# Masked scores of the scan on the array's column halves, in a hybrid RWKV-7 and attention trunk

## The chip, the cores and the metric

The kernel runs on all 8 cores of one Trainium2 chip, one program with each core's own rows. The metric is the device time of the slowest core, in microseconds (us). TensorE makes all matrix products. A product has a stationary operand, whose columns become the output's partitions, and a moving operand, whose columns become the output's columns; the contraction runs over the partitions of both. VectorE (DVE), ScalarE (ACT) and GpSimd (POOL) do the elementwise work, SyncE (SP) issues most transfers.

## The reference

Two request groups (a prompt of 2048 rows, and 8 sequences of 16 new rows) go through two layers. Layer 0 mixes tokens with an RWKV-7 recurrence over a 64 x 64 state per head, 16 heads:

```python
def step(S, inp):
    r_t, w_t, k_t, v_t, kk_t, a_t = inp
    sa = jnp.einsum('bhvk,bhk->bhv', S, -kk_t)
    S = (S * w_t[:, :, None, :] + sa[..., None] * (kk_t * a_t)[:, :, None, :]
         + v_t[..., None] * k_t[:, :, None, :])
    return S, jnp.einsum('bhvk,bhk->bhv', S, r_t)
```

Layer 1 is windowed attention. Each layer ends in a projection, a layer norm and a gated embedding. Outputs are the rows of both groups, the last row and state of layer 0, and the shared keys and values.

## The kernel before

The program is a row of phases: a1 and a2 make the projections and the decayed factors of layer 0, a3 (`phase_a3`) is the scan, then the output projection, attention and its output projection. The change is in the scan alone.

The scan does not step row by row. A tile is 128 rows; there are T = 16 prompt tiles and one tile with the sample rows, 17 in all. In a tile, the recurrence of a head is a triangular system over its 128 rows. Two matrices of 128 x 128 per head come from the factors `fac_a`, `fac_sb` (the b factor) and `fac_k`, each [64 channels of a head, 128 rows], two heads on top of each other on the 128 partitions:

- slot i = 0: `fac_a` stationary, `fac_sb` moving; the mask clears what is above the diagonal of one orientation,
- slot i = 1: `fac_k` stationary, `fac_a` moving; the mask clears the other side.

`scores(t, q)` (line 1393 on) makes both for the four heads 4q to 4q+3 of tile t. `e` picks the head of a pair, and with it the partitions 0 to 63 or 64 to 127 and the PSUM bank `psc[e]`; `k` picks one of two pairs, `i` the slot. So a call is 8 matmuls, on line 1408, and fills both banks with 4 x 128 columns each. VectorE's `take_scores` (line 1760) multiplies each bank by the masks while it copies it into `sc`; GpSimd (1709) subtracts the identity, ScalarE (1617) makes the float16 copy `na`, VectorE (1767, 1774) the first blocks of `tu`.

The inverse of the system is then built in six levels. In `level`, TensorE makes `pm` = `na` x `tu` for two groups of 8 heads (line 1428), VectorE masks it into `mp` (1797), TensorE makes the level's products `pm`, `pu` (1438, 1440), and ScalarE turns them back into `tu` (1625). After the levels, `correct` makes a residual and a correction (1455, 1456, 1468), which VectorE adds into `ufin` (1811).

Between these stages TensorE has four places a level, 24 in all, to fill with other work, and `plan` puts it there by a fixed table: the blocks of scores of the next tile in places 2, 6, 10 and 14 (3, 7, 11 and 15 where the tile before is one of the last four, which are computed in full), the previous tile's `sa` (1525) and `p` (1545) products, and, for tiles 0 to 12, the value projection in 16 units (1559 to 1561). In the places 2, 6, 10, 14 the block stands after the level products of group 0 and ahead of those of group 1. The units run in this order on TensorE's queue whatever waits.

A block of scores waits for the transfers of its factors, and for VectorE to have taken the block before out of the same banks (`sc_taken`). Tile 0's four blocks come before the first step; for them alone TensorE first waits for `zeroed`, the clear of `st_prompt` by VectorE (1890), which shares no data with them. VectorE's next works there are three copies into `mp` (1892) and the first `take_scores`, which waits for all copies, ScalarE's three (1696) too.

Of the kernel before, what the change touches and what calls it, by code (L numbers as in the profile page):

```python
# [38 lines left out]
P = 128  # L39
# [4 lines left out]
HD = 64  # L44
# [17 lines left out]
def wait(eng, sem, value):  # L62

    if value > 0:
        eng.wait_ge(sem, value)
# [1077 lines left out]
def phase_a3(nc, m, io, out_sems, arena, wv, wv_low, place, w_out, mu, signals, old, early):  # L1143
# [13 lines left out]
    with ExitStack() as ctx:  # L1157
# [9 lines left out]
        fac_k, fac_a, fac_sb = early.fac_k, [early.fac_a0, early.fac_a1], early.fac_sb  # L1167
# [38 lines left out]
        bank = lambda name: ctx.enter_context(nc.psum_tensor("a3_" + name, [P, 512], F32))  # L1206
        psc, pm, pu, pch = ([bank(f"{n}{i}") for i in range(2)] for n in ("psc", "pm", "pu", "pch"))
# [8 lines left out]
        zeroed, mp_set = sem("zeroed"), sem("mp_set")  # L1216
# [177 lines left out]
        def _(pe):  # L1394
            def scores(t, q):

                if q == 0:
                    pe.wait_ge(fac_loaded[t % 2], 16 * (t // 2 + 1))
                    pe.wait_ge(scored_loaded, 32 * (t + 1))

                    wait(pe, cor_ready, (t - 1) * 4)
                wait(pe, sc_taken, t * NB + 2 * q)
                for k in range(2):
                    j = 2 * q + k
                    for i, (left, right) in enumerate(((fac_a[t % 2], fac_sb), (fac_k, fac_a[t % 2]))):
                        for e in range(2):
                            half = slice(e * HD, (e + 1) * HD)
                            last = nc.tensor.matmul(psc[e][:, (i * 2 + k) * P:(i * 2 + k + 1) * P], left[half, j, :],  # L1408
                                                    right[half, j, :], start=True, stop=True)
                last.then_inc(sc_filled, 1)  # L1410

            def level(t, l, fill):
# [152 lines left out]
            def plan(t):  # L1565


                slots = [[] for _ in range(len(LEVELS) * FILLS)]

                def spread(units, first, end):  # L1570
                    for i, unit in enumerate(units):
                        slots[first + i * (end - first) // len(units)].append(unit)

                def links(part):
                    return [(chain, t - 1, part, j) for j in range(0, NB, 2 if part == "rs" else 1)]

                if t > 0 and full(t - 1):
                    for part, at in (("rs", FULL_RS), ("sa", FULL_SA), ("o", FULL_O), ("p", FULL_P)):
                        spread(links(part), *at)
                elif t > 0:  # L1580
                    spread(links("sa"), *SA_SLOTS)
                    spread(links("p"), *P_SLOTS)
                if t < T:
                    for q in range(QUADS):
                        slots[FULL_SCORES[q] if t > 0 and full(t - 1) else SCORE_SLOTS[q]].append((scores, t + 1, q))
                if t < PRE:
                    spread([(values, t, h, j) for h in range(2) for j in range(NB)], *V_SLOTS)
                return [slots[i * FILLS:(i + 1) * FILLS] for i in range(len(LEVELS))]
# [14 lines left out]
                if t < TILES:  # L1603
                    correct(t, lambda q: run([(chain, t, "x", j) for j in (range(2 * q, 2 * q + 4) if q % 2 == 0 else ())]))

            pe.wait_ge(zeroed, 1)
            for q in range(QUADS):
                scores(0, q)
            for t in range(TILES + 1):
# [139 lines left out]
        def _(dve):  # L1749
# [138 lines left out]
                    finish_y(dve, nc.vector, FULL)  # L1888

            nc.vector.memset(st_prompt[:, :, :], 0.0).then_inc(zeroed, 1)  # L1890
            for i in range(3):
                nc.vector.tensor_copy(mp[i][:, :, :], m["ident"].unsqueeze(1).to_broadcast([P, NH, P])).then_inc(mp_set, 1)

# [11 lines left out]
class Uses:  # L1905
# [8 lines left out]
    def bank(self, t, what):  # L1914
        return self.before(t, what) % 2
# [986 lines left out]
```

## Time and profile before

| | us |
|---|---|
| median of 3 runs | 1778.74 |
| the runs | 1771.37 to 1785.82 |
| span of the profiled execution, slowest core | 1773.7 |
| spans of its eight cores | 1750.1 to 1773.7 |
| TensorE busy, matmul | 1492.5 (84%) |
| VectorE busy | 1109.0 (63%) |
| ScalarE busy | 866.5 (49%) |
| GpSimd busy | 416.4 (23%) |

Of the profiled execution the page gives the span, 1773.7 us from first to last instruction, as its own time; it is 5.0 us below the median of the runs. Busy time counts an engine's instruction records. The records of matmuls are pipelined: each is longer than its share of the array, so the spacing of starts, not a record's length, is what a matmul costs. A float32 matmul of the program is two records. "64*128" after a matmul is the stationary tile (contraction rows * columns), "64x128" the moving operand (partitions x columns).

### The profile page before, as it was taken

Reading aid. Unit: us, or ns where it says so; the run is one execution under the profiler, and the core shown is the slowest. Engines: PE = TensorE matmul, PEld = TensorE weight load, DVE = VectorE, ACT = ScalarE, POOL = GpSimd, SP = SyncE. Lnnn points to the kernel's source line nnn. Section 1 sums busy time; section 2 is a strip of 40 time slices with the busy share of each in tenths; the row PEclk is TensorE's granted clock in tenths of the full one; section 3 lists DMA queues with packets and bytes.
Section 4 is the critical chain, followed back from the end, with each engine's and each line's share of the span. In section 5 each row is a group of like instructions: output and inputs, shape, how many; then the busy total and the mean of one; then the engine's idle time right before and its main releaser. Section 6 shows DMA issues by size and latency. Waiting matters only on the chain. (4 is left out here: it accounts for less than half of the span.)

```text
span 1773.7 us, 42150 instructions; the slowest of 8 cores (1750.1 to 1773.7 us)
## 1 busy us (share of the span) xinstructions
PE 1492.5 (84%) x17640; PEld 1099.0 (62%) x17640; DVE 1109.0 (63%) x1970; ACT 866.5 (49%) x1707; POOL 416.4 (23%) x311
## 2 busy tenths in 40 slices
PE   5999999998397699999999999987775799588777
PEld 4666666566255477777777777776664456466545
DVE  6878888767574666666666666666535433346442
ACT  5777777565442345444445444444312324445433
POOL 1111111101252433343333333224310123100021
PEclk8999999999599799999999999999875899699789
DMA  7354434476754232222222322234225810732241
GB/s 203 119 185 149 149 144 152 153 244 202 244 179 144 78 92 74 73 74 74 75 83 74 86 85 74 73 103 144 98 89 184 255 54 37 224 98 84 78 155 42
DMA packets 133285, 218.46 MB, mean 123 GB/s; under 512 B 53740, under 2 KB 55564, under 8 KB 133096
## 3 DMA queue, kind: packets, MB, share of 16 engines
q1 hardware_dynamic: 133096, 215.76, 38.6%
q8 instruction: 140, 2.29, 0.5%
q14 instruction: 49, 0.40, 0.1%
HBM read 153.85 MB, written 61.88 MB: 122 GB/s over the span
## 5 line engine op out<-in xcount | busy, mean ns | idle before, releaser
L1625 ACT CAST a_tu<-a_pm 128x512 f16<-128x512 f32 x198 | 116.2, 587 | 245.0 <-PE a_pu L1440 245.0
L1797 DVE TENSOR_TENSOR a_mp<-a_pm,masks 128x512 f16<-128x512 f32 x198 | 133.4, 684 | 73.8 <-PE a_pm L1428 73.6
L1709 POOL TENSOR_TENSOR a_sc<-a_sc,masks 128x512 f32<-128x512 f32 x68 | 99.4, 1463 | 228.6 <-DVE a_sc L1760 228.5
L835 PE MATMUL a_pk<-a_wk,a_mix_high 128*128 128x512 f32 x256 | 147.2, 575 | 0.0
L673 POOL TENSOR_TENSOR a_rn<-a_clip,a_minus_half 128x8 f32<-128x8 f32 x34 | 55.7, 1637 | 384.8 <-DVE a_clip L737 384.8
L1760 DVE TENSOR_TENSOR a_sc<-a_psc,masks 128x512 f32<-128x512 f32 x136 | 87.5, 685 | 83.9 <-PE a_psc L1408 79.9
L1438 PE MATMUL a_pm<-a_tu,a_mp 128*128 128x64 f16 x1584 | 121.2, 194 | 9.5 <-DVE a_mp L1797 9.4
L1440 PE MATMUL a_pu<-a_mp,a_tu 128*128 128x64 f16 x1584 | 120.5, 193 | 0.0
L1625 ACT CAST a_tu<-a_pu 128x512 f16<-128x512 f32 x198 | 117.8, 595 | 0.0
L1438 PEld LDWEIGHTS a_pm<-a_tu,a_mp 128*128 128x128 f16 x1584 | 105.0, 98 | 18.2 <-DVE a_mp L1797 11.0
L1559 PE MATMUL a_pch<-wv,a_mix_high 128*128 128x512 f32 x208 | 103.8, 499 | 7.6 <-issue 7.0
L1440 PEld LDWEIGHTS a_pu<-a_mp,a_tu 128*128 128x128 f16 x1584 | 101.9, 98 | 12.3 <-issue 0.3
L1428 PE MATMUL a_pm<-a_tu,a_na 128*128 128x64 f16 x1584 | 80.0, 194 | 25.3 <-ACT a_tu L1625 17.4
L836 PE MATMUL a_pk<-a_wk,a_mix_low 128*128 128x512 f32 x256 | 100.8, 394 | 0.0
L837 PE MATMUL a_pk<-a_wk_low,a_mix_rough 128*128 128x512 bf16 x256 | 100.5, 393 | 0.0
L1428 PEld LDWEIGHTS a_pm<-a_tu,a_na 128*128 128x128 f16 x1584 | 65.1, 98 | 42.3 <-ACT a_tu L1625 19.9
L1957 POOL TENSOR_TENSOR out_z<-out_z,out_par 128x1024 f32<-128x1024 f32 x7 | 16.6, 2365 | 303.0 <-DVE out_z L1952 303.0
L1811 DVE TENSOR_TENSOR a_ufin<-a_psc,a_tu 128x512 f32<-128x512 f32 x68 | 43.8, 686 | 62.9 <-PE a_psc L1468 62.9
L1560 PE MATMUL a_pch<-wv,a_mix_low 128*128 128x512 f32 x208 | 82.5, 397 | 0.0
L1561 PE MATMUL a_pch<-wv_low,a_mix_rough 128*128 128x512 bf16 x208 | 81.6, 392 | 0.0
L1717 POOL TENSOR_TENSOR a_n_low<-a_sc,a_na 128x512 f16<-128x512 f32 x68 | 77.4, 1170 | 16.3 <-PE a_pm L1456 16.3
L1408 PE MATMUL a_psc<-early_fac_sb,early_fac_a 64*128 64x128 f32 x544 | 63.5, 310 | 14.8 <-DVE a_st L1890 7.2
(429 smaller groups left out, 4306.9 us busy)
## 6 DMA issues: line engine op xcount, KB each, us to landing
factors<-a_stage SPq DMA_DIRECT2D x110, 256.0 KB, 2.3
a_wr<-in_a_w_in SPq DMA_DIRECT2D x8, 2048.0 KB, 10.0
a_xs<-in_x_tiles SPq DMA_DIRECT2D x20, 516.0 KB, 4.4
tok_k<-a_kh SPq DMA_DIRECT2D x34, 256.0 KB, 3.3
tok_b<-a_bh SPq DMA_DIRECT2D x34, 256.0 KB, 3.6
early_fac_a<-factors SPq DMA_DIRECT2D x17, 512.0 KB, 4.4
early_fac_sb<-factors SPq DMA_DIRECT2D x17, 512.0 KB, 4.3
early_fac_k<-factors SPq DMA_DIRECT2D x17, 512.0 KB, 5.3
```

Of the source, the lines that this page charges most:

```text
L835: nc.tensor.matmul(out, high[:, j, :], w_high[:, j, cols], start=(j == 0), stop=False)
L836: nc.tensor.matmul(out, low[:, j, :], w_high[:, j, cols], start=False, stop=False)
L837: last = nc.tensor.matmul(out, rough[:, j, :], w_low[:, j, cols], start=False, stop=(j == n - 1))
L1428: last = nc.tensor.matmul(pm[g][:, i * HD:(i + 1) * HD].rearrange("p (n c) -> p n c", c=b), na[t % 2][:, h, :], half_cols(tu_t[:, h, 1, :] ...
L1438: nc.tensor.matmul(pm[g][:, cols].rearrange("p (n c) -> p n c", c=b), mp[l][:, h, :], half_cols(tu_t[:, h, 0, :], b, 0), start=True, stop= ...
L1440: last = nc.tensor.matmul(pu[g][:, cols].rearrange("p (n c) -> p n c", c=b), tu_t[:, h, 0, :], half_cols(mp[l][:, h, :], b, 1), start=True ...
L1559: nc.tensor.matmul(out, mix_high[:, j, :], wv[:, j, cols], start=(j == 0), stop=False)
L1560: nc.tensor.matmul(out, mix_low[:, j, :], wv[:, j, cols], start=False, stop=False)
L1625: last = nc.scalar.copy(half_cols(tu[t % 2][:, group[g], i, :], b, i), src)
L1709: nc.gpsimd.tensor_tensor(a, a, m["ident"].unsqueeze(1).to_broadcast([P, 4, P]), ALU.subtract).then_inc(nega_ready, 1)
L1760: nc.vector.tensor_tensor(sc[:, 0:2 + t % 2:1 + t % 2, 4 * q + e:4 * q + 4:2, :], psc[e][:, :].rearrange("p (i k c) -> p i k c", i=2, k=2) ...
L1797: nc.vector.tensor_tensor(half_cols(mp[l][:, group[g], :], b, 1), pm[g][:, :].rearrange("p (h n c) -> p h n c", h=HH, c=b), mask, ALU.mult ...
```

## The change

Of the slot i = 0 the mask clears one quarter of every 128 x 128 matrix (stationary columns 0 to 63 against moving columns 64 to 127), of slot i = 1 the opposite one. Each matmul is cut in two by its stationary columns, 64 to either column half of the array. One of the two has all 128 moving columns, the other only the 64 that the mask does not clear. The quarters that are no longer written are multiplied by zeros of the mask; the two banks are cleared once at the start, so that what is there is a number.

```diff
@@ scores(t, q) @@
                 wait(pe, sc_taken, t * NB + 2 * q)
+                lower, upper = (fac_a[t % 2], fac_sb), (fac_k, fac_a[t % 2])
+                first, second, both = slice(0, HD), slice(HD, P), slice(0, P)
                 for k in range(2):
                     j = 2 * q + k
-                    for i, (left, right) in enumerate(((fac_a[t % 2], fac_sb), (fac_k, fac_a[t % 2]))):
+                    for i, (left, right), out_rows, out_cols in ((0, lower, second, both), (0, lower, first, first),
+                                                                 (1, upper, first, both), (1, upper, second, second)):
+                        at = (i * 2 + k) * P
                         for e in range(2):
                             half = slice(e * HD, (e + 1) * HD)
-                            last = nc.tensor.matmul(psc[e][:, (i * 2 + k) * P:(i * 2 + k + 1) * P], left[half, j, :],
-                                                    right[half, j, :], start=True, stop=True)
+                            last = nc.tensor.matmul(psc[e][out_rows, at + out_cols.start:at + out_cols.stop], left[half, j, out_rows],
+                                                    right[half, j, out_cols], start=True, stop=True)
                 last.then_inc(sc_filled, 1)
@@ TensorE, before the first block @@
-            pe.wait_ge(zeroed, 1)
+            pe.wait_ge(zeroed, 3)
@@ VectorE, at the start of the scan @@
             nc.vector.memset(st_prompt[:, :, :], 0.0).then_inc(zeroed, 1)
+            for bank in psc:
+                nc.vector.memset(bank[:, :], 0.0).then_inc(zeroed, 1)
```

TensorE, in place 2 of step 0: the first block of tile 1's scores, with the last level product of group 0 ahead of it and the first of group 1 behind (`a_pm`, `a_pu` are the level's banks, `a_psc` the score banks, numbers are buffers; the output's partitions x its columns; "x2" are the two heads `e`). Before:

```order
L1440 MATMUL a_pu<-a_mp_7751,a_tu_7749 128x64
L1408 MATMUL a_psc<-early_fac_sb,early_fac_a_60 128x128 x2
L1408 MATMUL a_psc<-early_fac_a_60,early_fac_k 128x128 x2
L1408 MATMUL a_psc<-early_fac_sb,early_fac_a_60 128x128 x2
L1408 MATMUL a_psc<-early_fac_a_60,early_fac_k 128x128 x2
L1438 MATMUL a_pm<-a_tu_7749,a_mp_7751 128x64
```

Now:

```order
L1444 MATMUL a_pu<-a_mp_7751,a_tu_7749 128x64
L1412 MATMUL a_psc<-early_fac_sb,early_fac_a_60 64x128 x2
L1412 MATMUL a_psc<-early_fac_sb,early_fac_a_60 64x64 x2
L1412 MATMUL a_psc<-early_fac_a_60,early_fac_k 64x128 x2
L1412 MATMUL a_psc<-early_fac_a_60,early_fac_k 64x64 x2
L1412 MATMUL a_psc<-early_fac_sb,early_fac_a_60 64x128 x2
L1412 MATMUL a_psc<-early_fac_sb,early_fac_a_60 64x64 x2
L1412 MATMUL a_psc<-early_fac_a_60,early_fac_k 64x128 x2
L1412 MATMUL a_psc<-early_fac_a_60,early_fac_k 64x64 x2
L1442 MATMUL a_pm<-a_tu_7749,a_mp_7751 128x64
```

8 matmuls became 16, and per pair of heads the column halves follow each other as second (128 columns), first (64), first (128), second (64). The neighbours are the same, here and in all other places.

VectorE, from its entry into the scan to the first masking. Before:

```order
L1748 UNCONDITIONAL_BRANCH
L1890 MEMSET a_st 128x512
L1892 CAST a_mp_7751<-masks 128x2048
L1892 CAST a_mp_7752<-masks 128x2048
L1892 CAST a_mp_7753<-masks 128x2048
L1760 TENSOR_TENSOR a_sc<-a_psc,masks 128x2x2x128 x8
```

Now:

```order
L1752 UNCONDITIONAL_BRANCH
L1894 MEMSET a_st 128x512
L1896 MEMSET a_psc 128x512 x2
L1898 CAST a_mp_7751<-masks 128x2048
L1898 CAST a_mp_7752<-masks 128x2048
L1898 CAST a_mp_7753<-masks 128x2048
L1764 TENSOR_TENSOR a_sc<-a_psc,masks 128x2x2x128 x8
```

The two clears stand ahead of the copies and of everything else that VectorE does in the scan; TensorE's first block waits for both.

## Rows read from the trace of the kernel before

**Rows 1.** The page: TensorE's busy time; in 40 slices, its busy tenths and granted clock.

```profile
PE 1492.5 (84%) x17640; PEld 1099.0 (62%) x17640; DVE 1109.0 (63%) x1970; ACT 866.5 (49%) x1707; POOL 416.4 (23%) x311
...
PE   5999999998397699999999999987775799588777
...
PEclk8999999999599799999999999999875899699789
```

**Rows 2.** One step: length; busy us of PE, PEld, DVE, ACT, POOL; clock; DMA.

```profile
682.65:723.78 41.13, 38.43 (x676) 30.10 (x673) 27.82 (x49) 19.88 (x37) 14.57 (x10) 1.00 0.29 79
```

**Rows 3.** TensorE's waits from 640 to 1150 us: total, times, longest.

```profile
PE a_pm L1428 <- ACT a_tu L1625: 12.1, 13, 0.9
PE a_pch L1525 <- DVE a_ufin L1811: 11.9, 12, 1.0
PE a_pch L1559 <- issue: 7.0, 12, 0.6
```

**Rows 4.** The scores' line, slot 0's matmul records: ns min/median/max, first and last start.

```profile
L1408 PE MATMUL a_psc<-early_fac_sb,early_fac_a x544: 272/272/579, 575.4 to 1249.4; 64*128 64x128 f32 x182
```

**Rows 5.** Timeline of TensorE, one block of scores: start, us to the last end.

```profile
908.19 0.49 PE L1408 MATMUL a_psc<-early_fac_sb,early_fac_a 64*128 64x128 f32 x4
908.51 0.39 PE L1408 MATMUL a_psc<-early_fac_a,early_fac_k 64*128 64x128 f32 x4
908.74 0.39 PE L1408 MATMUL a_psc<-early_fac_sb,early_fac_a 64*128 64x128 f32 x4
908.96 0.39 PE L1408 MATMUL a_psc<-early_fac_a,early_fac_k 64*128 64x128 f32 x4
909.28 0.50 PE L1559 MATMUL a_pch<-wv,a_mix_high 128*128 128x512 f32 x1
```

**Rows 6.** Timeline of TensorE, the state product and the `sa` products.

```profile
922.64 2.00 PE L1476 MATMUL a_pch<-a_st,early_fac_a 64*128 64x64 f32 x32
...
929.16 1.15 PE L1525 MATMUL a_pch<-a_xs,a_ufin 128*64 128x64 f32 x32 [1.00 <-DVE a_ufin L1811]
```

**Rows 7.** Timeline of TensorE, 512 moving columns, and products on four column quarters.

```profile
329.04 4.20 PE L230 MATMUL a_pr<-a_wr,a_mix_r 128*128 128x512 f32 x9
...
425.35 0.40 PE L212 MATMUL a_pk<-a_wk,a_mix_k 128*16 128x128 f32 x8
425.57 0.24 PE L212 MATMUL a_pk<-a_wk_low,a_mix_rough 128*16 128x128 bf16 x4
425.62 0.40 PE L212 MATMUL a_pk<-a_wk,a_mix_k 128*16 128x128 f32 x8
```

**Rows 8.** Timeline around that block: ScalarE's turn of group 0, TensorE's next use.

```profile
908.77 0.59 ACT L1625 CAST a_tu<-a_pu 128x512 f16<-128x512 f32 x1
...
911.34 0.40 PE L1428 MATMUL a_pm<-a_tu,a_na 128*128 128x64 f16 x8
```

**Rows 9.** Timeline in step 14, behind the block that starts at 1173.40.

```profile
1174.67 1.29 DVE L1760 TENSOR_TENSOR a_sc<-a_psc,masks 128x512 f32<-128x512 f32 x2 [0.45 <-issue]
...
1175.87 1.28 DVE L1797 TENSOR_TENSOR a_mp<-a_pm,masks 128x512 f16<-128x512 f32 x2
...
1176.61 0.20 PE L1438 MATMUL a_pm<-a_tu,a_mp 128*128 128x64 f16 x1 [0.27 <-DVE a_mp L1797]
```

**Rows 10.** Timeline at the entry into the scan, tile 0's first blocks.

```profile
574.74 5.50 ACT L1696 CAST a_mp<-masks 128x2048 f16<-128x2048 f32 x3 [5.39 <-PEq L899]
574.90 0.48 DVE L1890 MEMSET a_st<- 128x512 f32 x1 [4.23 <-PEq L899]
...
576.03 0.64 PE L1408 MATMUL a_psc<-early_fac_a,early_fac_k 64*128 64x128 f32 x4
...
576.46 0.64 PE L1408 MATMUL a_psc<-early_fac_sb,early_fac_a 64*128 64x128 f32 x4
...
580.27 1.29 DVE L1760 TENSOR_TENSOR a_sc<-a_psc,masks 128x512 f32<-128x512 f32 x2 [1.54 <-ACT a_mp L1696]
...
581.61 0.80 PE L1408 MATMUL a_psc<-early_fac_sb,early_fac_a 64*128 64x128 f32 x4 [4.09 <-DVE a_sc L1760]
```

## The prediction

> **What bounds the kernel now.** I began with the page. TensorE has work in 84% of the span, and in slices 15 to 26 it reads 9 tenths or more throughout, at a granted clock of 9 tenths or more [rows 1]. These slices are the scan. Its slice-digits say busy, not bound, so I took one step of the scan by itself (the stretch from one tile's first block of scores to the next one's): 41.13 us, with 38.43 us of matmul records, 27.82 of VectorE and 19.88 of ScalarE [rows 2]. The reader is to see that no other engine comes near TensorE, and that 2.7 us of a step are idle on it. The view of waits for some twelve such steps says where: 12.1 us for ScalarE's turning of `tu`, 11.9 us for `ufin`, 7.0 us at the first value block [rows 3]. So a step is TensorE's own list of work, plus about 2.6 us of waits that come once per step. Work taken off that list shortens the step, unless it only lengthens one of those waits.
>
> **What a block of scores costs.** The timeline of TensorE shows one block (one call of `scores`, four heads). It is 8 matmuls in the program and 16 in the trace: each float32 matmul is two records, and slot i = 0 alone, half of them, has 544: 17 tiles x 4 blocks x 8 [rows 4]. The block starts at 908.19 and the next work at 909.28, so it occupies 1.09 us. Its groups of 4 records start at 908.51, 908.74 and 908.96, 0.225 us apart [rows 5]. A group is the two records of the head on partitions 0 to 63 and the two of the head on 64 to 127. The two heads use different row halves of the array and run side by side, so I speak of pairs: two pairs in 0.225 us is 0.1125 us a pair, 8 pairs are 0.90 us, and 0.19 us of the 1.09 are entry and drain. To its last end the block takes 1.16 us, of which 0.26 is then fixed.
>
> What sets 0.1125 us, the 128 stationary columns or the 128 moving ones? Two neighbours answer. `state_product` has the same 64 x 128 stationary tile but only 64 moving columns: 32 records, 16 pairs, in 2.00 us; less 0.26 that is 0.109 us a pair. Halving the moving columns saved nothing, so the stationary columns cost that much by themselves. The `sa` products have 64 stationary columns, in alternating column halves, and 64 moving: 16 pairs in 1.15 us, less 0.26 is 0.056 us a pair [rows 6]. And a float32 record with 512 moving columns needs 4.20 us for nine, less its tail about 0.45 each, a quarter of which is 0.11 for 128 columns [rows 7]. So on one tile of the array a record costs about the larger of two prices, each 0.11 us per 128 columns: stationary and moving. Under the change the stationary price halves, while the moving price of 128 columns stays.
>
> **The change, part by part.** (1) Each old matmul (128 stationary, 128 moving) becomes two: 64 stationary with 128 moving, and 64 stationary with 64 moving. A block becomes 16 matmuls, 32 records, 16 pairs: 8 pairs with 128 moving columns and 8 with 64. Half of each kind lies in either column half. If the column halves run side by side, each has 4 x 0.1125 + 4 x 0.058 = 0.68 us of work, where 0.058 is the 0.056 of [rows 6] rounded to the warm spacing. Against 0.90 that saves 0.22 us a block. (2) There are 32 weight loads and 32 matmuls in that time, a record every 0.021 us. The densest stream in the trace is the 16-column products of the sample rows: 12 records from 425.35 to 425.62, 0.023 each, on four column quarters at once [rows 7]. If the engine can take records no faster than this, the block is 32 x 0.023 = 0.73 us and the saving 0.17. I take 0.20, between the two ends. Those same rows show what the change needs. In program order a quarter's two float32 records are adjacent and the next quarter's follow. Yet eight of them, each with 128 moving columns, take 0.22 us, as if all four quarters began at once; had each waited for its forerunner's start, the eight would take four times 0.11 us.
>
> The Trainium skill, page "TensorE: Matmul & The Clock Gate", Part 3, says of overlap that a weight load overlaps running matmuls only where the row group differs. By that rule the column halves would gain nothing from each other, which is rival B. The trace disagrees for column halves of full height: 0.056 us a pair for `sa`, whose two tiles share all rows.
>
> (3) Who benefits. In steps 0 to 12 the block stands between the two groups' level products. ScalarE's `tu` for group 0 ends at 909.36 and is wanted at 911.34 [rows 8], so TensorE never meets it 0.2 us sooner. Group 1's products come after the block and so do their ScalarE turn, the next level's wait and the 0.9 us wait of [rows 3], all of which move with it. The 1.0 us for `ufin` is in the correction, which has no scores in it. In steps 13 to 15 there is less filler, and VectorE's order carries the block: its end releases the masking at 1174.67, then the level's mask at 1175.87, and TensorE waits 0.27 us for that at 1176.61 [rows 9]. There the block is on the path too. So all 64 blocks of tiles 1 to 16 count in full: 64 x 0.20 = 12.8 us. (4) Tile 0 has four blocks before the first step, at the lower clock (1.2 GHz): groups 0.43 us apart instead of 0.225. The first is hidden, as its scores are only taken at 580.27, after ScalarE's copies. The other three are exposed, since TensorE waits for VectorE at 581.61 [rows 10]. Twice 0.20 is 0.4 us each, 1.2 to 1.3 us. (5) The two clears of the score banks stand on VectorE behind the clear of the state, for which TensorE's first block waits. A clear of 128 x 512 in SBUF took 0.48 us; one in PSUM is not in the trace, and the 0.65 of a masking pass over a score bank (two in 1.29) is my upper end. So TensorE starts 1.0 to 1.3 us later. VectorE's own slack before 580.27 is 1.54 us and ScalarE's copies end at 580.24 [rows 10], so it costs nothing; without that cover it would be 1.0 to 1.3 us, once. (6) The masks' reads by VectorE are unchanged, 1.29 us a block.
>
> Sum: 12.8 + 1.3 = 14 us less (12 to 15.4 with the ends of the block's price). The profiled execution spans 1773.7 us and would span 1759.6; this span is 5.0 us below the median of the runs, 1778.7, which becomes **1765 us**.
>
> **Rivals.** *A, program order.* The new matmuls run side by side only within a group of equal tiles: none starts before an earlier one. Per pair of heads, 128-column records start at 0 and 0.11 in one column half, the 64-column ones at 0.11 and 0.17 in the other, then 0.23 and 0.34, then 0.34 and 0.40: 0.455 us against 0.45 now. Nothing is won: 1779. The Trainium skill, same page and part, says that matmuls are monotone in start and end; that would be this case. Against it stand the eight records in 0.22 us of [rows 7]. For it: no stretch mixes long and short records on four tiles. 15%.
> *B, the column halves do not overlap when the rows are split too.* The trace has row halves side by side and column halves side by side, never both; the four 64 x 64 tiles are new. The block then is 8 x 0.1125 + 8 x 0.058 = 1.36 us instead of 0.90: 64 x 0.46 + 3 x 0.9 = 32 us more, 1811. The point from which it decides: the halves could overlap for 0.68 us, and once they overlap for less than 0.46 of that, the block is longer than now. 16%.
> *C, capped.* TensorE takes these records no faster than one in 0.025 us, a little slower than the densest stream of [rows 7]. The block is 32 x 0.025 = 0.80 us and saves 0.10: 64 x 0.10 + 3 x 0.2 = 7 us less, 1772. For it: twice the instructions for the same columns. 12%. The Trainium skill, same page, Part 1, has just such a floor, about 25 ns from start to start; the 0.023 us of [rows 7] lies below it.
> *D, more than the sum.* If the entry of a block (0.19 us) shrinks as well, by 0.08 or so, since a smaller tile has a shorter first load, the saving is 0.28 a block: 19 us less, 1760. 12%.
> My forecast keeps 45%.
>
> **How the numbers follow.** A comparison of this kernel can tell about 1% (18 us) from no change. The forecast lies within that, and so do A and C. Faster by over 1% comes from D and from the upper edge of the forecast (0.12 + 0.10): 22%. Slower by over 1% is B, with 2% for what I don't see: 18%. The rest, 60%, is within 1%. The range: low end 1755, D with the runs' own spread (they lie 7 us to either side of their median); high end 1784, A with a little of it. B, at 1811, is left out.
>
> **What would show it.** The block from first start to next work: 0.87 to 0.92 us (forecast), 1.09 (A), about 1.55 (B). Starts of the 64-column records beside those of the 128-column ones, some 7 ns apart, show that four tiles run. A step of 40.3 us instead of 41.13. The waits of [rows 3] unchanged. The first masking still about 5.4 us after VectorE's first clear. If a step shortens by less than four times what a block does, the path was not TensorE's list, and my reading of [rows 2, 3] is wrong.

## The result: 0.5% and 0.9% faster, within what was forecast

Timed side by side, the changed kernel takes 1771.2 us (median of 22 runs), the kernel before 1778.2 (22 runs); the ratio is 0.9951, 95% interval [0.9934, 0.9969]. (In some runs the cores of one die get a lower clock and take some per cent longer; the medians hold them, the ratios leave them out.) A second look at the same kernel (below, `again`) gave 1762.8 us and 0.9906 [0.9869, 0.9943]. The forecast was 1765 with a range of 1755 to 1784. Its path to that number misses in several places, though, and they nearly cancel. This section shows them in the profile after. First the page, as in [rows 1]:

```profile
PE 1482.0 (84%) x18728; PEld 1090.8 (62%) x18728; DVE 1109.8 (63%) x1972; ACT 866.5 (49%) x1707; POOL 416.1 (24%) x311
...
PE   5899999998496599999999999886766699598688
...
PEclk8999999999698699999999999988875799699889
```

There are 1088 more matmul records (68 blocks, 16 more in each), in 10.5 us less busy time. One block of scores, TensorE's timeline, to be read against [rows 5]:

```profile
816.35 0.44 PE L1412 MATMUL a_psc<-early_fac_sb,early_fac_a 64*64 64x128 f32 x8
816.53 0.39 PE L1412 MATMUL a_psc<-early_fac_a,early_fac_k 64*64 64x128 f32 x8
816.73 0.39 PE L1412 MATMUL a_psc<-early_fac_sb,early_fac_a 64*64 64x128 f32 x8
816.86 0.39 PE L1412 MATMUL a_psc<-early_fac_a,early_fac_k 64*64 64x128 f32 x8
817.18 0.51 PE L1563 MATMUL a_pch<-wv,a_mix_high 128*128 128x512 f32 x1
```

From 816.35 to the next work at 817.18 is 0.83 us, where it was 1.09: 0.26 less, not 0.20. The records of the four 64 x 64 tiles start 7 ns apart (645.330, .337, .344, .350 in one block). Over a step (length, busy us of PE, PEld, DVE, ACT, POOL, clock, DMA share, GB/s) that is:

```profile
845.59:885.65 40.06, 37.37 (x740) 29.21 (x737) 27.71 (x49) 19.83 (x37) 14.56 (x10) 1.00 0.28 81
```

It was 41.13 in [rows 2]. The shortest step of any core is 40.03 (before 41.10): 1.07 less, four times 0.26. TensorE's waits from 640 to 1150 us (total, times, longest), against [rows 3]:

```profile
PE a_pm L1432 <- ACT a_tu L1629: 14.5, 16, 0.9
PE a_pch L1529 <- DVE a_ufin L1815: 11.8, 12, 1.0
PE a_pch L1563 <- issue: 7.0, 12, 0.6
...
PE a_psc L1412 <- issue: 1.9, 2, 1.1
```

The three old waits keep their 0.9, 1.0 and 0.6 us. (The first has 16 instead of 13 because the fixed window cuts the shorter steps elsewhere: in steps 1 to 12 nearly every core has 24 of these waits and 13.4 us of them, before and after, one of 0.93 and one of 0.19 a step.) The last line is new: twice, in the middle of a block, TensorE waited for nothing that the profile shows. The entry, against [rows 10]:

```profile
575.36 0.48 DVE L1894 MEMSET a_st<- 128x512 f32 x1 [4.11 <-PEq L899]
575.95 1.03 DVE L1896 MEMSET a_psc<- 128x512 f32 x2
...
577.03 0.69 PE L1412 MATMUL a_psc<-early_fac_sb,early_fac_a 64*64 64x128 f32 x8 [8.26 <-DVE a_psc L1896]
...
580.73 1.29 DVE L1764 TENSOR_TENSOR a_sc<-a_psc,masks 128x512 f32<-128x512 f32 x2 [0.36 <-ACT a_mp L1700]
```

The two clears took 1.03 us (the bounds were 1.0 to 1.3). VectorE's slack of 1.54 us shrank to 0.36 and the first masking starts 5.37 us after the first clear, as before: they cost nothing.

Now the sum. With 1.07 for each of steps 1 to 12, the same for steps 13 to 15 and 2.1 us at the entry (eight blocks) it would be 18 us. The table adds up the traces by stretch, as means over the eight cores (the scan begins with VectorE's first clear; a step k runs from VectorE's first `ufin` of a tile to that of the next):

| us | before | changed | again | 0.26 a block would give |
|---|---|---|---|---|
| ahead of the scan (unchanged code) | 570.1 | 574.8 | 571.3 | 0 |
| entry and step 0 | 61.2 | 59.7 | 59.5 | -2.1 |
| steps 1 to 12 | 495.8 | 486.3 | 485.2 | -12.8 |
| steps 13 to 16 | 184.0 | 189.4 | 186.1 | -3.2 |
| step 17 | 52.4 | 52.3 | 52.1 | 0 |
| behind the scan (unchanged code) | 397.7 | 393.5 | 393.0 | 0 |
| whole | 1761.2 | 1755.9 | 1747.1 | -18 |

Four things need a cause. Steps 1 to 12 give 9.5 and 10.6 instead of 12.8; steps 13 to 16 get longer; the unchanged code behind the scan gets 4 us shorter; and the first look's code ahead of the scan takes 4.7 us longer. The last has nothing to do with the change. The granted clock of the first look's cores read 0.81 for 31.1 us of that stretch, in the mean; before and in the second look it never did. The same stretch of core 7, first changed, then before (length; busy PE, PEld, DVE, ACT, POOL; clock; DMA):

```profile
370.50:385.00 14.50, 14.50 (x47) 8.15 (x46) 7.58 (x14) 6.60 (x12) 1.64 (x1) 0.81 0.57 193
```

```profile
370.50:385.00 14.50, 14.50 (x80) 10.14 (x79) 9.34 (x17) 7.23 (x17) 1.64 (x1) 1.00 0.81 273
```

Of the experiments below, those whose traces hold 20 to 48 us at 0.81 there reach the scan at 571.2 to 575.6, and those that hold none at 570.2 to 572.2 (one, before +256, at 574.5).

### The profile page after: what moved, and what is told of

It is laid out like the page before. It is cut to its first block and busy times, and to the rows that moved or that the text cites. A ratio compares the mean times of both kernels' runs of the same rounds, so it can differ in the third digit from the quotient of the medians.

```text
span 1769.6 us, 44328 instructions; the slowest of 8 cores (1738.7 to 1769.6 us)
## 1 busy us (share of the span) xinstructions
PE 1482.0 (84%) x18728; PEld 1090.8 (62%) x18728; DVE 1109.8 (63%) x1972; ACT 866.5 (49%) x1707; POOL 416.1 (24%) x311
## 5 line engine op out<-in xcount | busy, mean ns | idle before, releaser
L1442 PEld LDWEIGHTS a_pm<-a_tu,a_mp 128*128 128x128 f16 x1584 | 107.6, 99 | 16.4 <-DVE a_mp L1801 9.5
L1432 PE MATMUL a_pm<-a_tu,a_na 128*128 128x64 f16 x1584 | 80.9, 195 | 25.1 <-ACT a_tu L1629 17.2
L1721 POOL TENSOR_TENSOR a_n_low<-a_sc,a_na 128x512 f16<-128x512 f32 x68 | 77.5, 1171 | 16.3 <-PE a_pm L1460 16.3
L1634 ACT ACTIVATE a_xs<-a_pch 128x512 f32<-128x512 f32 x34 | 18.4, 594 | 117.0 <-PE a_pch L1487 117.0
```

Source lines behind the costliest of these rows:

```text
L1432: last = nc.tensor.matmul(pm[g][:, i * HD:(i + 1) * HD].rearrange("p (n c) -> p n c", c=b), na[t % 2][:, h, :], half_cols(tu_t[:, h, 1, :] ...
L1442: nc.tensor.matmul(pm[g][:, cols].rearrange("p (n c) -> p n c", c=b), mp[l][:, h, :], half_cols(tu_t[:, h, 0, :], b, 0), start=True, stop= ...
```

## The experiments

The theories: **F**, the longer stream of TensorE's instructions costs something where a piece of it is fetched from memory; **L**, the last steps are set by transfers and VectorE and give back what TensorE wins; **C**, with less matmul work TensorE is granted less clock; chance.

### The same kernel again

No edit.

> The changed kernel once more, beside the next three on the same chip. In its first trace a block of scores fell from 1.09 to 0.83 us, which over 64 warm blocks and three cold ones is some 18 us; the time fell by 8.7. Theory F (instruction stream): the 1,088 added weight loads and as many matmuls must be brought in, TensorE stalls on them and its clock dips after a stall. Theory L (last steps): the steps 14 to 16 are set by transfers and VectorE, not by TensorE's list, and give back what the block saved there. Theory C (clock): less matmul work, less granted clock. All three expect 5 to 12 us less than before here; F expects again more stalls inside steps 1 to 12 than in the kernel before (first trace: 23 us over the eight cores against 9), L expects steps 14 to 16 again longer than before, and if the stretch before the scan, which the change leaves alone, is no longer 6 us later, that was chance.

Measured: 1762.8 us, 0.9906. The step of 40.03, the longer steps 13 to 16 and the shorter end came again. 3.5 us of the difference between the two looks at the changed kernel lie ahead of the scan and 3.3 in steps 13 to 16. Ahead of the scan only the first had the clock of 0.81. In steps 13 to 16 the cores spent 42.5 us at 1.2 GHz the first time and 35.7 the second (before 31.2), and half of the 6.8 us between them is 3.4.

### Split tiles, all columns

```
-  ... (0, lower, first, first), (1, upper, first, both), (1, upper, second, second)):
+  ... (0, lower, first, both), (1, upper, first, both), (1, upper, second, both)):
```

> The split alone: every matmul is cut in two by its stationary columns, but all pieces keep 128 moving columns, so nothing is saved. 16 matmuls a block as in the change. By my price per tile of the array a column half has 8 pairs of 0.1125 = 0.90 us, as before: block 1.05 to 1.09 us. F: the added instructions now cost by themselves: 6 to 10 us slower than before, with stalls in steps 1 to 12 as in the change. L and C: within 3 us of before.

The block, all 32 records of which now have 128 moving columns:

```profile
725.06 0.45 PE L1412 MATMUL a_psc<-early_fac_sb,early_fac_a 64*64 64x128 f32 x8
725.33 0.40 PE L1412 MATMUL a_psc<-early_fac_a,early_fac_k 64*64 64x128 f32 x8
725.54 0.40 PE L1412 MATMUL a_psc<-early_fac_sb,early_fac_a 64*64 64x128 f32 x8
725.76 0.40 PE L1412 MATMUL a_psc<-early_fac_a,early_fac_k 64*64 64x128 f32 x8
726.09 0.20 PE L1442 MATMUL a_pm<-a_tu,a_mp 128*128 128x64 f16 x1
```

1.03 us against 1.09. So of the 0.26 us the split itself gives 0.05 to 0.06 (the entry: the second group starts 0.27 us after the first, not 0.32), and the dropped quarter 0.20 to 0.21. The step is 40.89, 0.21 less: four times the block again. Time 1782.8, ratio 1.0006 [0.9963, 1.0049]. Steps 13 to 16 took 187.4 us, and the end behind the scan 393.5, as in the changed kernel, with almost no shorter block. That speaks for F, against L. The forecast of F for the whole, 6 to 10 us slower, did not come: the ratio shows no change. Its cores had only 1.3 us at 1.2 GHz in steps 1 to 12 (before 3.4), so this run gives nothing to C; the next one does.

### Three slots of four

This kernel leaves out a quarter of the products of the scores.

```
+                        if t > 0 and i == 1 and k == 1:
+                            continue
```

> The kernel before without one of the four groups of a block (slot i = 1 of pair k = 1) in tiles 1 to 16: 6 matmuls a block instead of 8, the output of that slot is stale. Saves nearly what the change saves in a block, with fewer instructions instead of more: block 1.09 - 0.225 = 0.865 us, steps 1 to 12 at 41.13 - 0.90 = 40.2 us. F: the whole 64 x 0.225 = 14 us arrive in the time, 12 to 16 us less than before. L: 9 to 11 us less (the 12 us of steps 0 to 12, less what the last steps give back). C: 6 to 9 us less, with more time at the half clock than before.

Measured: block 0.87 us, step 40.18 (0.92 less, four times 0.22 is 0.88), 1771.8 us, 0.997 [0.9942, 0.9998]. So a block that is 0.22 us shorter with fewer instructions bought no more time than the change did. Its end behind the scan stayed at 398.2. F had expected 12 to 16 us here and got 5. In its profiled run, which took 1777.9 us, much of what is missing is clock: the cores spent 13.7 us of steps 1 to 12 at 1.2 GHz (before 3.4) and 38.3 of steps 13 to 16 (before 31.2). That is what C said of this kernel. Half of these 17 us is 9 us. The other kernels with a shorter step have 3.8 to 8.5 us at 1.2 GHz in steps 1 to 12, those that keep it 1.3 to 3.4; but the halves in turn, whose step is longer, have 9.0, so C stays open.

### The clears alone

```
-            pe.wait_ge(zeroed, 1)
+            pe.wait_ge(zeroed, 3)
...
+            for bank in psc:
+                nc.vector.memset(bank[:, :], 0.0).then_inc(zeroed, 1)
```

> The kernel before with the two clears of the score banks and TensorE's wait for them, nothing else. My prediction put them at nothing, since VectorE's first masking waits for ScalarE's copies until 580.24 anyway: within 2 us of before, VectorE's first masking no later against ScalarE's first copy. A rival: the clears lengthen VectorE's list, which was only 1.54 us ahead: up to 1 us later, which a time cannot show but the trace can.

Measured: 1770.6 us, 0.9969 [0.9944, 0.9993]; steps 41.10, every stretch within 2 us of before. The clears cost nothing. A kernel with only added work comes out 0.3% faster, so I read no difference of 0.3% as an effect from here on, and of the 0.5% of the first look not much is left as evidence by itself.

### The column halves in turn

```
+                for which in (second, first):
+                    for k, (i, ...) in itertools.product(range(2), (... the four tiles ...)):
+                        if out_rows is not which:
+                            continue
```

> The changed kernel with the same 16 matmuls of a block in another order: first the eight of the upper column half (two long, six... in pairs: per slot one tile, both heads), then the eight of the lower one. Everything is computed as in the reference. In the changed kernel the four tiles start 7 ns apart although, in program order, a long record of one column half stands ahead of the short one of the other: so TensorE takes records of a tile out of program order at least over a group of four matmuls. Theory O (the queue is deep: the order within a block doesn't matter): the block stays at 0.83 us, first start to next work, and its two column halves start side by side. Theory P (the column halves run side by side only when their records stand close together in program order): the block is serial by column half, 16 records of 0.056 to 0.1125 us a pair in each, 0.68 us + 0.68 us + about 0.15 = 1.5 us, a step is 4 x 0.7 = 2.7 us longer than 40.03 (42.7), the whole kernel 64 x 0.7 = 43 us longer than the changed one. Between the two lies a queue of some 8 records.

```profile
774.29 0.44 PE L1414 MATMUL a_psc<-early_fac_sb,early_fac_a 64*64 64x128 f32 x4
774.56 0.28 PE L1414 MATMUL a_psc<-early_fac_a,early_fac_k 64*64 64x64 f32 x4
774.68 0.39 PE L1414 MATMUL a_psc<-early_fac_sb,early_fac_a 64*64 64x128 f32 x8
774.85 0.39 PE L1414 MATMUL a_psc<-early_fac_a,early_fac_k 64*64 64x128 f32 x8
775.08 0.28 PE L1414 MATMUL a_psc<-early_fac_sb,early_fac_a 64*64 64x64 f32 x4
775.19 0.39 PE L1414 MATMUL a_psc<-early_fac_a,early_fac_k 64*64 64x128 f32 x4
775.51 0.20 PE L1444 MATMUL a_pm<-a_tu,a_mp 128*128 128x64 f16 x1
```

Between the two expectations: 1.22 us (and 1789.1 us for the whole, one run). One column half runs alone for 0.39 us (8 records), then both side by side (16 records), then the other alone. The second half's first record is the 17th in program order and starts when 8 have started: TensorE reached about 8 records ahead in this order, no further. Within the changed kernel's groups of four tiles it never needs more. The shortest step is 41.55, 0.45 longer than before (four times 0.13 is 0.5). Rival A was wrong for the change's order and would be half right for this one.

### The same split for the state product

```
-  nc.tensor.matmul(parity_cols(2 * j + e), factor[half, j, :], state(c)[half, j, :],
+  for tokens in token_halves:
+      nc.tensor.matmul(parity_cols(2 * j + e)[tokens, :], factor[half, j, tokens], state(c)[half, j, :],
```

> The changed kernel, and beside it the products of the state (32 records, 16 pairs, with 128 stationary and 64 moving columns, 2.00 us in rows 6) split by their stationary columns on the two column halves as well: 32 matmuls, 64 records, 32 pairs with 64 stationary and 64 moving columns in two column halves. Everything is computed as in the reference. Block theory: a pair costs 0.056 us in one column half and the two run side by side, so the 64 records have 16 x 0.056 = 0.90 us, but a record can't be taken faster than about one in 0.021 us (32 in 0.67 us in the changed block of scores), so 64 x 0.021 = 1.34 us: the group of products falls from 2.00 to 1.1 to 1.55 us, once per tile plus the few products outside the full tiles: steps 1 to 12 fall from 40.03 to about 39.5. In all 17 to 21 times 0.5 to 0.9 = 8 to 19 us less than the changed kernel: 1745 to 1760 median. Theory F (each further instruction costs something, as TensorE stalls at fixed places of its stream while instructions are fetched): 32 more instructions of 2 x 32 per tile, stalls in steps 1 to 12 rise from 2.2 to 2.8 us towards 3 us, and the last steps lengthen again, so 5 us or less of it shows in the time. Theory L (the last steps are set by transfers): steps 13 to 16 stay at 186 to 189 us and only steps 1 to 12 shorten.

> The kernel before, with only the products of the state split by their stationary columns on the two column halves; the scores are those of the kernel before. Everything is computed as in the reference. If split tiles are what pays and the blocks add up, steps 1 to 12 fall from 41.10 by what the changed kernel with the same split falls from 40.03 (0.4 to 0.9 us), and the time is 8 to 19 us under the kernel before. By theory F the time falls by less than the steps do, as the stream of instructions is longer here too; by theory L steps 13 to 16 don't shorten.

The product in the changed kernel, and with the split alone:

```profile
755.10 2.00 PE L1480 MATMUL a_pch<-a_st,early_fac_a 64*128 64x64 f32 x32
```

```profile
758.03 1.16 PE L1477 MATMUL a_pch<-a_st,early_fac_a 64*64 64x64 f32 x64
```

Twice the records in 0.84 us less. They start 0.94 us from first to last, 0.015 apart, so the floor of 0.021 that I had assumed was none. Steps fall by the same 0.84, to 40.26 alone and to 39.19 with the change. Alone: 1757.6 us, 0.9899 [0.9872, 0.9926]. Both: **1745.9 us, 0.9831 [0.9808, 0.9855]**, whose interval lies below those of both kernels. F had allowed 5 us or less of it to show, and 17 and 25 us under the two looks at the changed kernel did. Steps 13 to 16, which hold six of these groups of 32 records, fell to 180.2 alone and to 174.3 with both, which L had excluded. Six times 0.84 and twelve times 0.26 are 8.2 us, and 9.7 came, with 7 us less at 1.2 GHz (24.0). Alone, 6.8 of the 16.7 us between the means of the traces lie behind the last `ufin`, where no such product is.

### The long halves alone

This kernel leaves out the matmuls of 64 moving columns, and so a quarter of the scores.

```
-  for i, ... in ((0, lower, second, both), (0, lower, first, first), (1, upper, first, both), (1, upper, second, second)):
+  for i, ... in ((0, lower, second, both), (1, upper, first, both)):
```

> The changed kernel without its matmuls of 64 moving columns: the quarter of a score tile that holds the first 64 rows with the first 64 columns for slot 0 (and the last with the last for slot 1) isn't made, so part of the computation is left out. A block has 8 matmuls, 16 records, as many as in the kernel before, so the stream of instructions has exactly the old length and only the block is shorter: 8 pairs in two column halves, 4 x 0.1125 = 0.45 us of work, 0.55 to 0.62 from first start to next work against 0.83 (changed) and 1.09 (before). Theory F (the longer stream costs the stalls, the longer transfer of tok_v in step 15 and the slower last steps): stalls in steps 1 to 12 fall back to 0.7 us a core, the transfer of tok_v in tile 15 to 6.5 us, steps 13 to 16 to 178 to 181 us (184.0 less 12 times 0.25 to 0.5), steps 1 to 12 to 39.1: 64 x 0.5 + 1.5 = 33 us less than before, about 1745. Theory L (the last steps are bound by transfers and VectorE, whatever TensorE does): steps 13 to 16 stay at 184 us or more, the tok_v transfer keeps its 8 us, and the time is 1753 or more.

Measured: block 0.60 us, step 39.10 (2.00 less; four times 0.49), 1751.4 us, 0.9842 [0.9813, 0.9871]. The late transfer of F is gone: `tok_v` lands 6.4 us after the issue of `tok_b`, as before. But steps 13 to 16 took 182.0, only 2.0 less than before where 12 blocks are worth 5.9. TensorE's waits for ScalarE in steps 14 and 15 rose from 4.5 to 6.1 us, and the time at 1.2 GHz from 31 to 36 us. So L holds in part: in the last steps part of a shorter block, here some 1.6 us of 5.9, turns into waiting. Half of the 5 us more at 1.2 GHz is 2.5 us beside it. F, with 1745 us, was 6 us too low.

### Moving the stream of instructions without changing the work

If F is right, it should be enough to shift the stream. The traces show its pieces, the packets of the instruction queue, 16 KB each: 140 on every core before, 148 in the changed kernel. 68 blocks with 32 more instructions each are 2176, so a packet holds between 242 and 272. I took 256, of which 2176 is 8.5 times; the shifts below test it. Half a packet can be had by waits that are long over. I call the place of the packets' ends in the code the phase of the stream.

```
+            for _ in range(256):
+                pe.wait_ge(fac_loaded[0], 16)
             pe.wait_ge(zeroed, 1)
```

> The kernel before, with 128 more instructions in TensorE's stream just ahead of the scan (256 waits for fac_loaded that are long over, two to an instruction). No work changes. The 68 changed blocks have 32 more instructions each than the old ones, 2176, which is 8.5 times 256; the stalls of TensorE lie 256 instructions apart. So behind the scan this kernel meets the unchanged code in the same phase (128 further on, modulo 256) as the changed kernel does. Theory F (a fetch of instructions every 256 of them costs where it falls): in the last 93 us the 'issue' waits of TensorE fall from 1.8 us a core (before) to 0 (changed), and that stretch from 93.1 to about 90 us; and the transfer of tok_v in tile 15, during which before runs from instruction 73 to 205 (modulo 256) and the changed kernel from 201 to 77, over the end of a group, takes 7.8 to 8.4 us instead of 6.5, and TensorE's wait for it in step 15 2.6 to 3.1 us instead of 1.2. Rival R (what differs comes from the blocks being shorter, or from chance): last stretch 93 us with 1.8 us of issue waits, tok_v 6.5 us, wait 1.2 us. The waits themselves stand in TensorE's idle time of 7.2 us ahead of the first block; at 0.05 to 0.125 us each they take 6.4 to 16 us, so the scan starts 0 to 9 us later, the whole 1778 to 1787.

> The changed kernel with the same 128 more instructions ahead of the scan. Theory F: behind the scan its phase is that of the kernel before: last stretch 92 to 93 us with about 1.8 us of issue waits a core (90 and 0 in the changed kernel), and tok_v in tile 15 back to 6.5 us, TensorE's wait for it in step 15 to 1.2 us or a little more as the filler is shorter. Rival R: 90 us, 0, 8 us and 2.6 to 3.1 us as in the changed kernel. Block 0.83 us, undisturbed step 40.03 us in either case. The whole: the changed kernel (1763 to 1771) plus 0 to 9 us for the waits.

> The control: the kernel before with 256 more instructions ahead of the scan (512 waits, two to an instruction), a whole group. Theory F: all phases are those of the kernel before: last stretch 93 us with 1.8 us of issue waits, tok_v in tile 15 6.5 us, wait 1.2 us. If more instructions as such (or the idle time ahead of the scan) changed these numbers, they would be off here as much as with 128 or more. The waits take 13 to 32 us, less 7 us of idle time: 1784 to 1803 in all.

Means over the eight cores:

| | before | before +256 | changed +128 | before +128 | changed | again |
|---|---|---|---|---|---|---|
| last stretch (from the last `out_pturn` products to the end), us | 93.1 | 92.6 | 92.5 | 90.0 | 89.8 | 89.9 |
| TensorE's issue waits in it | 1.8 | 1.2 | 1.3 | 0 | 0 | 0 |
| `tok_v` landed after issue of `tok_b`, tile 15 | 6.5 | 6.7 | 6.5 | 8.1 | 8.0 | 8.4 |
| wait for `tok_v`, step 15 | 1.2 | 1.5 | 1.2 | 2.9 | 2.6 | 3.1 |
| steps 13 to 16 | 184.0 | 185.6 | 182.6 | 188.2 | 189.4 | 186.1 |
| of these at 1.2 GHz | 31.2 | 32.8 | 34.1 | 33.3 | 42.5 | 35.7 |

The first four lines cross over: the kernel before gets the changed kernel's numbers by 128 instructions and nearly its own back by 256, and the changed one gets those of before. What the scan's blocks do plays no part in them. Steps 13 to 16 go the same way, but there single cores lie up to 20 us apart and the time at 1.2 GHz changes too, so what of this line is phase is less certain. (128 added instructions delay the start of the scan by some 12 us and 256 by 29, both more than I had expected. So the whole times say nothing of this: 1786.2 for before +128, 1769.0 for changed +128, and 1805.0 for before +256, a run of each.) The rows show why. SyncE's issues of the `tok` loads in step 15 (start, us), core 0, before, changed, before +128 and changed +128:

```profile
1247.17 0.33 SPq L1326 DMA_DIRECT2D a_tok<-tok_b  x1
1247.55 0.43 SPq L1326 DMA_DIRECT2D a_tok<-tok_k  x1
1248.02 0.43 SPq L1328 DMA_DIRECT2D a_tok<-tok_v  x1
```

```profile
1231.90 0.33 SPq L1326 DMA_DIRECT2D a_tok<-tok_b  x1
1232.28 1.79 SPq L1326 DMA_DIRECT2D a_tok<-tok_k  x1
1234.11 0.43 SPq L1328 DMA_DIRECT2D a_tok<-tok_v  x1
```

```profile
1259.92 1.72 SPq L1326 DMA_DIRECT2D a_tok<-tok_k  x1
```

```profile
1254.02 0.49 SPq L1326 DMA_DIRECT2D a_tok<-tok_k  x1
```

The second issue takes 1.8 instead of 0.4 us, so everything behind it is late. From the issue of `tok_b` to that of `tok_v` it is 0.85 us on all eight cores before, and 1.80 in the mean of the changed kernel (0.85 on one core, 1.6 to 2.6 on the others). These are 0.95 of the 1.5 us by which `tok_v` lands later; the rest of them I can't place. In the same moment a packet of instructions is under way. The DMA view of the changed kernel from 1232.0 to 1232.8, and of before +128 from 1259.8 to 1260.6, each have it; that of before has none between 1246.0 and 1253.6:

```profile
q8 instruction: 1, 0.02, 10.0%
```

```profile
q8 instruction: 1, 0.02, 10.7%
```

It is no single case. Over all thirteen traces and all cores 257 issues of `tok_k` took more than 0.9 us, and 255 of them overlap such a packet; of the 1476 shorter ones 285 do.

What TensorE then waits for in step 15, core 0, changed:

```profile
PE a_pch L1480 <- DMA a_tok<-tok_v: 3.3, 1, 3.3
PE a_pch L1504 <- DMA a_fac_r<-factors: 2.2, 1, 2.2
PE a_psc L1412 <- issue: 1.1, 1, 1.1
```

and before, where the same two are small:

```profile
PE a_pch L1476 <- DMA a_tok<-tok_v: 1.0, 1, 1.0
PE a_pch L1500 <- DMA a_fac_r<-factors: 0.6, 1, 0.6
```

The other way in which a fetch costs is that TensorE itself runs dry. Before, near the end, core 0, and the changed kernel in step 14, core 7:

```profile
1720.80 0.22 PE L212 MATMUL out_pout<-w_out_low,out_few_y_rough 128*16 128x128 bf16 x1 [1.47 <-issue]
```

```profile
1163.14 0.37 PE L1487 MATMUL a_pch<-a_tok,a_sc 128*64 128x64 f32 x1 [3.99 <-issue]
```

For both, a packet of the instruction queue landed 1.3 to 1.6 us before TensorE went on. From 640 us on, the thirteen traces have 176 such stops of over 0.6 us, and 175 of them end 1.2 to 1.6 us behind the landing of a packet; of TensorE's other records 5% start at that distance. And the one of 4 us pays twice: behind its 4 us, TensorE was granted half the clock.

```profile
1150.00:1155.00 5.00, 4.05 (x82) 3.63 (x84) 4.71 (x8) 3.44 (x7) 1.77 (x2) 1.00 0.92 200
1163.20:1166.50 3.30, 3.30 (x33) 3.09 (x33) 2.12 (x5) 1.09 (x2) 0.00 (x0) 0.50 0.12 30
```

The page counts the queue, before and after:

```profile
q8 instruction: 140, 2.29, 0.5%
```

```profile
q8 instruction: 148, 2.42, 0.6%
```

(All eight cores have these counts.) In steps 1 to 12 such stalls (a record later than its usual place by over 0.15 us, outside stretches at 1.2 GHz) take 0.7 us a core before and 2.2 and 2.8 in the changed kernel. With any shift it keeps about that: 1.8 with +128, while before has 0.5 and 0.2 with +128 and +256. So here it is not the phase. What orders the kernels is how many matmul records a step issues in a us: 16.3 in three of four (0.6 us of stalls), 16.4 in the kernel before (0.7, and 0.2 to 0.5 in its variants), 17.2 in the long halves alone (1.4), 17.5 with the state split alone (2.4), 17.7 and 18.0 in the halves in turn and the split alone (1.2 and 1.6), 18.4 in the changed kernel, 19.6 with the state split too (6.0). No run changes this rate by itself, so it is a reading and not a proof.

## Why the prediction held, and where it did not

- **What bounds the kernel**: held. Over six kernels the step moves by four times what a block does (1.03, 0.87, 0.83, 0.60, 1.22 us against 1.09 give 40.89, 40.18, 40.03, 39.10 and 41.55 against 41.10). The three waits of [rows 3] kept their length.
- **The price of a block, step 1 and 2**: the mechanism was right (column halves side by side, stationary and moving columns priced apart), the term was too small: 0.26, not 0.20, and beyond my upper end of 0.22. Two parts were missing from it. The entry and end of a block shrink, by 0.04 to 0.06, which is the mechanism of rival D. And the work between first and last start took 0.67 us, as the 0.68 had said; I had pulled it towards 0.73 by a floor of 0.023 us a record that doesn't exist: the state product starts one each 0.015. The Trainium skill's 25 ns from start to start ("TensorE: Matmul & The Clock Gate", Part 1) disagrees with this trace too.
- **Who benefits, step 3**: right for steps 0 to 12, too simple for 13 to 15. There I followed one block from [rows 9] and concluded that all of them count in full. The long halves alone show that they don't quite: TensorE's waits for ScalarE in steps 14 and 15 grew by 1.6 us. In the changed kernel with the phase of before they grew by 1.1 (4.5 to 5.6), and its steps 13 to 16 take 182.6 against 184.5 (the mean of before, the clears alone, and before +256): 1.9 us less of 3.2, with an uncertainty of some 2 us from the spread of the cores. What I had left out altogether is the clock. A line fitted through the 104 cores of all thirteen traces gives steps 13 to 16 half a us for each us at 1.2 GHz, and then 0.8 to 0.9 of what the blocks and groups in them are shorter. Whether the shorter blocks cause the time at 1.2 GHz no run shows.
- **Tile 0 and the clears, steps 4 and 5**: tile 0's blocks follow each other every 2.98 instead of 3.47 us, 0.49 less rather than the 0.4; the clears cost nothing, as said.
- **What the sum left out**: I noted that every matmul becomes two, and priced that only on TensorE. Its 2176 instructions also arrive by DMA. They cost 1.5 and 2.1 us of stalls in steps 1 to 12 of the two looks. With half of the 3.0 and 0.4 us more at 1.2 GHz this is 3.0 and 2.3 of the 3.3 and 2.2 us that were missing there. Their phase gave 3 us back behind the scan, and cost some 4 in steps 13 to 16, a part of which is time at 1.2 GHz.
- **The rivals**: A and C fell at the first block of 0.83 us, B as well; D was half right (0.28 expected, 0.26 found), and its 1760 lies as near to the two looks as my 1765 does. By the rule of the Trainium skill that a weight load overlaps running matmuls only where the row group differs (the same page, Part 3) the block would have been rival B's, about 1.55 us; this trace disagrees. The Trainium skill says in the same part that matmuls are monotone in their starts; the 8 records by which the second column half ran ahead disagree.
- **Why 1765 held then**: in part by luck. The blocks were worth 18 us where I had summed 14, and stalls, waits and clock that I did not see took a net 13 of them in the first trace and 4 in the second. Errors of opposite sign met. The first look lies 6 us above the forecast and the second 2 us below. Of the 8.8 us between their traces 3.5 lie ahead of the scan, where only the first had a clock of 0.81, and 3.3 in steps 13 to 16, where it had 6.8 us more at 1.2 GHz.

## What to carry to other kernels

Price a matmul on the array by the larger of its stationary and its moving columns per column half, and try splitting a product with few moving columns by its stationary columns first: the state product gave 0.84 us a step for one line, the scores with a quarter of the work dropped 1.07. Keep the halves adjacent in program order, as TensorE looked only 8 records ahead. When a change adds instructions, count them in groups of 256 (16 KB) and compare unchanged code ahead and behind. Look at the granted clock there first; what then is left is the phase of the fetches or chance, and padding by half a group tells which.

## What the runs showed of the hardware that I had not expected

- Four 64 x 64 tiles take float32 records 0.015 us apart (64 in 0.94 us), from a single stream.
- TensorE starts a record about 8 ahead of program order where its column half is free, and no more in the one order tried (the halves in turn: 0.39 us alone, then side by side).
- A fetch of 16 KB of instructions stretched a DMA issue of SyncE, another engine's queue, from 0.43 to 1.79 us; 255 of 257 stretched issues overlap one.
- At a fetch TensorE stopped for 0.7 to 4.0 us, and went on 1.2 to 1.6 us behind the packet's landing (175 of 176 stops); behind the stop of 4.0 us the granted clock read 0.50 for at least 3.3 us.
- A clear of 128 x 512 float32 in PSUM by VectorE takes 0.51 us, next to 0.48 in SBUF.
